# Expert loop of TensorE in a mixture-of-experts step: where tile counts are read, and when the fourth expert's loads are issued

**Profile.** The page is one execution under the profiler, slowest core; times in us unless marked ns, Lnnn a source line. Parts: engine busy times, 40 slices in busy tenths (PEclk is TensorE's granted clock), DMA queues, the critical chain, the costliest instruction groups (busy, mean ns, idle before and its releaser), DMA issues. The chain is left out here.

```text
span 748.8 us, 19333 instructions
## 1 busy us (share of the span) xinstructions
PE 681.6 (91%) x7579; PEld 448.4 (60%) x7579; DVE 371.7 (50%) x1049; ACT 212.2 (28%) x432; POOL 208.0 (28%) x339
## 2 busy tenths in 40 slices
PE   2999999998879999998899997799999999899981
PEld 0686467545546677665755557566676666676640
DVE  3200003449777732366735438555555555555556
ACT  4220016540444111367301111132323232232213
POOL 1121220275501210310100000244444444444432
PEclk9999999999998999999889998999999999999997
DMA  8983555603003413740294129799999999999754
GB/s 321 403 311 112 225 218 200 260 15 114 30 30 114 148 63 134 271 160 1 74 422 170 58 82 365 285 414 415 415 415 413 416 409 409 386 416 417 287 201 175
DMA packets 38419, 182.97 MB, mean 244 GB/s; under 512 B 5913, under 2 KB 6313, under 8 KB 22673
## 3 DMA queue, kind: packets, MB, share of 16 engines
q1 hardware_dynamic: 29968, 158.88, 53.6%
q0 software_dynamic: 8384, 23.12, 8.6%
HBM read 169.57 MB, written 15.28 MB: 247 GB/s over the span
## 5 line engine op out<-in xcount | busy, mean ns | idle before, releaser
L1809 PE MATMUL bank<-weights,x_hT 128*128 128x512 f32 x256 | 111.6, 594 | 0.0
L1793 PE MATMUL bank<-x_hT,weights 128*128 128x272 f32 x384 | 91.3, 399 | 0.0
L2106 PE MATMUL bank<-weights,R 128*32 128x256 f32 x1408 | 80.6, 379 | 6.6 <-issue 4.5
L1793 PEld LDWEIGHTS bank<-x_hT,weights 128*128 128x128 f32 x384 | 73.3, 193 | 17.6 <-issue 1.9
L1809 PEld LDWEIGHTS bank<-weights,x_hT 128*128 128x128 f32 x256 | 48.0, 190 | 59.2 <-issue 59.1
L859 POOL DMA_INDIRECT y_d<-R,x_hT x44 | 45.5, 1034 | 96.9 <-DVE R L1615 46.8
L2106 PEld LDWEIGHTS bank<-weights,R 128*32 128x32 f32 x1408 | 54.0, 110 | 30.2 <-issue 8.0
L1114 ACT ACT_TABLE_LOAD x44 | 56.5, 1283 | 19.6 <-DVEq L1230 18.9
L1114 ACT ACTIVATE R<-bank 128x128 f32<-128x128 f32 x44 | 12.3, 279 | 173.8 <-PE bank L2106 173.8
L853 POOL DMA_INDIRECT R<-h_d,x_hT x46 | 48.1, 1046 | 44.6 <-POOL x_hT L872 27.1
L2033 PE MATMUL bank<-weights,x_hT 128*128 128x512 f32 x128 | 59.4, 617 | 0.0
(11 more groups left out here) (358 smaller groups left out, 982.8 us busy)
## 6 DMA issues: line engine op xcount, KB each, us to landing
weights<-in_w_ada SPq DMA_DIRECT2D x24, 1024.0 KB, 11.2
weights<-in_w_exp_gate SPq DMA_DIRECT2D x16, 1024.0 KB, 10.8
weights<-in_w_exp_down SPq DMA_DIRECT2D x16, 1024.0 KB, 11.1
weights<-in_w_exp_up SPq DMA_DIRECT2D x16, 1024.0 KB, 11.3
R<-in_w_exp_down SPq DMA_DIRECT2D x16, 1024.0 KB, 11.2
weights<-in_w_in SPq DMA_DIRECT2D x7, 2048.0 KB, 9.2
R<-in_w_exp_up SPq DMA_DIRECT2D x8, 1024.0 KB, 11.1
R<-in_w_exp_gate SPq DMA_DIRECT2D x8, 1024.0 KB, 10.8
```

Of the source, the lines that this page charges most:

```text
L1793: ins = T.matmul(bank[b][:, 0:HALF], w[:, k, h * P:(h + 1) * P], hT[:, k, c * HALF:(c + 1) * HALF], start=(n == 0), stop=(n == KT - 1))
L1809: ins = T.matmul(bank[b][:, :], hT[:, k, i * P:(i + 1) * P], w[:, k, :], start=(k == 0), stop=(k == KT - 1))
L2106: ins = T.matmul(bank[2][32 * j:32 * j + 32, 0:2 * P].rearrange("p (w f) -> p w f", w=2), XT[:, k, :], W2[:, :, k, j * P:(j + 1) * P], sta ...
```

**Old kernel.**

| what | value |
|---|---|
| median of three runs | 749.17 us (748.63 to 752.94) |
| span of the profiled execution | 748.8 us |
| PE busy | 681.6 us (91%) |
| DVE busy | 371.7 us (50%) |
| PE busy, DMA share, 470 to 480 us | 6.78 us of 10, 0.48 |
| PE busy, DMA share, 480 to 490 us | 8.87 us of 10, 1.02 |
| PE busy, DMA share, 550 to 600 us | 48.91 us of 50, 1.02 |
| PE busy, DMA share, 650 to 700 us | 47.32 us of 50, 1.01 |
| moved per second, 550 to 600 us | 415 GB/s |

**Reference program.**

```python
g_idx = jnp.argmax(group_score, axis=-1)                      # one of 4 groups
e_local = lax.top_k(in_group, TOP_K)[1]                       # two experts inside it
gates = jnp.sum(jax.nn.one_hot(e_idx, N_EXPERTS) * w[..., None], axis=1)
for e in range(N_EXPERTS):                                    # D_MODEL 1024, D_EXPERT 512
    he = jax.nn.silu(t @ w_gate[e]) * (t @ w_up[e])
    y = y + gates[:, e:e + 1] * (he @ w_down[e])
```

**Change tried.** Three things change. On TensorE the marks `s_whole`, which nothing waits for, are left out. All sixteen tile counts are loaded into registers at once, between the tables "tab" and "gates", behind the wait for `s_rd` that stood after "gates" before; an expert's first tile number is then a sum of registers and isn't loaded. On the SyncE queue the wait for the first two gathers (`s_gath`) ahead of three pieces of the fourth expert and one of the third is left out.

```diff
-        s_whole = sem("expert_whole")
...
             both(sp, s_h2w)
-            for n in range(2):
-                sp.wait_ge(s_gath[n], 16)
             first_pieces(3, (2, 0, 1))
             first_pieces(2, (0,))
             taken(sp, "gates")
...
             keep_busy(7, 14)
+            pe.wait_ge(s_rd, 1)
+            tiles_of = [pe.value_load(ntile_i[0:1, e:e + 1], min_val=2, max_val=CAPT) for e in range(NE)]
             begin("gates")
...
             end("gates", ins)
-            pe.wait_ge(s_rd, 1)
             taken(pe, "tab")
...
-            def counts(e):
-
-                return (pe.value_load(ntile_i[0:1, e:e + 1], min_val=2, max_val=CAPT),
-                        pe.value_load(base_i[0:1, e:e + 1], min_val=0, max_val=MAXT))
-
-            def expert(e, nt, base):
+            def expert(e, base):
...
                 for c in range(4, 6):
                     pe.wait_ge(s_we[par][c], loads_done)
-                    pe.sem_inc(s_whole, 1)
-                following = counts(e + 1) if e + 1 < NE else None
-                with pe.Fori(1, nt) as i:
+                with pe.Fori(1, tiles_of[e]) as i:
                     gate_up(par, base + i)
                     down(par, base + i)
-                return following
-
-            here = counts(0)
+                return base + tiles_of[e]
+
+            base = 0
             for e in range(NE):
-                here = expert(e, *here)
+                base = expert(e, base)
```

**After the run.** Slower: a run takes 0.53% more time than it did.

The changed kernel takes 753.69 us (median of 20 runs, 750.19 to 756.89) against 749.48 us (20 runs) of the kernel before: ratio 1.0053, 95% interval 1.0039 to 1.0067. It is about 4 us slower. The profiled execution has a span of 752.8 us, against 748.8.

The account below looks back on a forecast made before the run. TensorE and the weight loads, meeting at the last expert, were taken to bound the kernel together; each gains about 3.5 us, a later pause a few tenths: 749.2 - 3.8 = 745.4 us, range 741.0 to 750.0.

Parts of the forecast that it names:

- The pauses of TensorE's loop: Before the experts' second tiles: 15 pauses of issue, 8.7 us in total, of which an estimated 7.5 us should go.
- The loads that had been held for the first two gathers: Four weight pieces on the load queue, issued at 477.13, could leave at least 4.3 us earlier.
- the first gather would be slowed: First gathers share the DMA engines with early loads: 3.15 us alone until the copy, 7.7 us under load.
- the 3 to 5 us of the prediction: At the front: the first tile, and the first buffer's release with it, would come 3 to 5 us later.
- The sixteen count loads ahead of the gates: Ahead of the gates: about 5 us, partly during TensorE's wait for the first gather; 0.58 us for two.
- the sum: At the last expert: TensorE about +4 - 7.5 = -3.5 us, load stream some -3.5 us, one pause a few tenths.
- The load stream would gain 4.3 to 6.6 us: Weight loads: gain 4.3 to 6.6 us, less about 2 us where the fifth expert's loads wait; some -3.5 us.

**Why the prediction was wrong.**

The forecast was 745.4 us, 4 us faster; measured were 753.69 us, 4 us slower. Point by point:

- **The pauses of TensorE's loop, 8.7 us in the kernel before, would mostly go: right.** 0.2 us are left.
- **The loads that had been held for the first two gathers would leave at least 4.3 us sooner, and the first gather would be slowed: right.** Counted from the routing's table in the same execution, the loads leave 5.8 us sooner (2.7 instead of 8.4 us) and the first gather's rows are copied 3.2 us later (10.5 instead of 7.3). With the early loads as the only change the first tile started 2.2 us later, somewhat less than the 3 to 5 us of the prediction.
- **The sixteen count loads ahead of the gates would take about 5 us, partly hidden: wrong, and this is the step that failed.** It divided the pause seen in the loop (0.58 us for two loads) by two, and the sum then had no term for these loads at all: the front stood in it as +4 us for the slowed gather. But that pause was only what stuck out behind the matmuls issued before it. With nothing beside them, sixteen loads left a pause of 9.8 us, 0.61 us each, in which TensorE did nothing; sixteen more added 10.5 us. That one load per expert, put back into the loop, left only 0.4 us of pauses in all shows the hiding.
- **The load stream would gain 4.3 to 6.6 us and lose about 2 us again where the fifth expert's loads wait, some 3.5 us to the good: wrong, as a consequence.** Those loads wait for the first expert's buffer. The first tile starts 7.2 us later behind the table and they leave 6.6 us later. A second wait was overlooked: the fourth expert's last two pieces wait until VectorE has copied the gates, and leave 18.1 us behind the table instead of 13.6. The DMA share is 0.60 in a stretch of 16 us where it was 1.01. In the 30 us behind the table 8.9 MB are moved instead of 10.0 MB, 2.8 us of load stream at 414 GB/s. In the loop the DMA engines are full (1.01) before and after, and about half of it comes back: the last expert's up weights come 1.1 us later than before, where the sum had them 3.5 us sooner. TensorE was ready for them 2.1 us sooner; the sum had 3.5.
- **TensorE's clock was left out: an omission.** Over the pause the granted clock fell to 0.50, and gates and first tile ran slow (2.27 us instead of 1.32, about 5.1 instead of 3.66). At the last expert TensorE, now ahead, waited 3.5 us for weights; behind it the granted clock was 0.50 again and that tile took 6.32 us in the profiled execution. But with the loads held again the last expert's tile ran at 1.00 behind a wait of 3.58 us, so the fall there is not certain. The changed kernel's 20 runs fit that: the twelve with a mean granted clock of 0.956 to 0.964 took 755.2 us (median), the eight with 0.967 to 0.970 took 752.7. That it is the fall at the last expert that parts them is not shown.

**The main cause of the 4 us is the pause of 9.8 us that the sixteen count loads put ahead of the first tile; it holds back the fourth expert's last two weight pieces, which wait for the gates, and the release of the first weight buffer, and so sets back a load stream that is full to the end; and TensorE, ahead of the weights and behind the pause, falls to half clock (granted 0.50).** How much each of the two held loads costs was not tested apart. Four measurements carry this. With the loads held for the gathers again and the count loads left at the front, the kernel still took 753.1 us. With twice the count loads there, 10.5 us more of pause, it took 764.45 us, 10 to 11 us more. With one count load per expert in the loop instead it took 749.38 us, no different from the kernel before. And with matmuls that keep the clock up (1.00) behind the pause and at the last expert, while the sixteen loads stay ahead of the gates, it took 751.59 us: some 2 us of the loss went with the clock and some 2.4 us stay with the late loads. How these two parts divide is uncertain, since the intervals are 1.0 to 1.4 us wide on either side and the 2 us are barely clear of them.

The early loads are no gain by themselves either: alone they cost 2.3 us (751.94 us), because the slowed gather starts the first tile 2.2 us later, that tile is slow (5.78 instead of 3.66 us), and TensorE, with its pauses, then comes to the last expert after the weights. Removing the pauses alone gained nothing (749.19 us): in its trace TensorE waits 5.0 us for the weights of an earlier expert and 0.49 us for the last. Only together, and without the front loads, do they pay: with the clock kept up over the two short waits that are left the kernel took 745.98 us, ratio 0.9957 (0.994 to 0.9974). The predicted time was there to be had, with a kernel that doesn't load sixteen counts in one go.

**What to carry to other kernels.**

A pause seen beside busy work can be the part of a cost that couldn't be hidden (here 0.58 us for two loads, and 0.4 us in all with one load per expert): where the work is moved to a place with nothing to hide it, price it by its whole duration, which the same instruction shows when it stands alone (here 0.61 us for each). Where two streams finish together, ask of each change what it does to everything that a load waits for, a buffer's release or another engine's copy, since a load stream that is full to the end may make up only part of a late start (here 2.8 us behind at the front, 1.1 us at the last expert). And a forecast in which an engine waits where it hadn't waited before has to look at what that engine's clock does behind the wait (here the same tile took 3.66 to 6.32 us).

**What I had not expected.**

- A load of one value into a TensorE register costs 0.61 to 0.66 us with nothing around it (9.81 us for sixteen, 10.5 us for sixteen more), yet one per expert in the loop is almost free (0.4 us of pauses in all), while two with two marks showed 0.58 us on average.
- A matmul of the fp32 identity, 128 x 128, shows as two in the trace and takes about 0.24 us at full clock (24 took 5.62 us); I had reckoned half, which is what one of its two rows takes (28 rows in 3.39 us ahead of the pause), so that the first two fills overran the waits that they were to cover.
- TensorE's clock seems to reach the weights through the buffers: with the pause of 9.8 us filled by such matmuls, and otherwise unchanged, the last expert's weights came 227.7 us behind the routing's table instead of 228.8; with matmuls ahead of the last expert too 228.0, and with those alone 228.9. The fifth expert's loads, which wait for the first buffer, left 25.7, 26.7, 25.7 and 26.8 us behind the table in these four. Each is one execution.
- The fall of the clock behind a wait is not certain: waits of 3.50 and 3.06 us were followed by tiles of 6.32 and 5.19 us (granted clock 0.50 in their first 2 us), waits of 3.58 and 3.87 us by tiles of 3.66 us (1.00). What decides it stays open.
